# One decoder block on one core: attention pairs laid over 176 weight units, values stationary on column halves, tanh gates, and token halves at two stage ends

### Which function is being tuned?

```python
h = rms_norm(x, norm_mix_pre)
a_qkv, b_q, b_kv, b_gate, c_q, c_k, c_v, m_gate = split(h @ w_in)      # 15664 columns
# A: 3 dilation groups x 8 heads of 64; each group: softmax(q k^T * SCALE + bias) v,
#    the groups summed with weights from softmax of their log-sum-exps
wts = softmax(stack(lses)); o_a = wts[0]*outs[0] + wts[1]*outs[1] + wts[2]*outs[2]
# B: 16 heads of 64; o_cmp from 15 compressed blocks (two small matmuls with gelu), o_sel, o_win
o_b = gates[..., 0]*o_cmp + gates[..., 1]*o_sel + gates[..., 2]*o_win  # gates = sigmoid(b_gate)
# C: 8 heads, two maps each
attn = p[:, 0] - lam * p[:, 1]; o_c = rms_norm(attn @ v, sub_gain) * (1.0 - lam_init)
g = sigmoid(m_gate)
mixed = g[0]*(o_a @ w_branch_a) + g[1]*(o_b @ w_branch_b) + g[2]*(o_c @ w_branch_c)
x = x + rms_norm(mixed @ w_out, norm_mix_post)
h = rms_norm(x, norm_mlp_pre)
x = x + rms_norm(square(relu(h @ w_up)) @ w_down, norm_mlp_post)
```

### What was edited?

- The units of B's and C's projections and of the gates now form one row of 176 slots. Attention pairs stand at slots 0 to 134 of it: A's pairs as soon as A's queries, keys and values are there, B's every third slot, C's every fifth. The transposes of one pair, the value product of another and the scores of a third stand behind one unit.
- Probabilities are divided by their sums (and multiplied by their gates) before they are transposed. A's three groups use one maximum per pair of heads and accumulate in one PSUM bank. C's two maps are subtracted before the transposes, so that a pair has three transposes and three matmuls in place of six and six.
- For A and B, values are stationary (64 columns, the two heads on the two halves of the columns) and the transposed probabilities move, 256 and 128 columns; outputs come out transposed, and only C's are transposed afterwards.
- Gates are tanh on ScalarE alone, with the factor 0.5 taken up in later steps; the gelu likewise.
- The weights of the compression (w1k, w1v) are loaded after the last pair, in place of along B's pairs.
- The last chunk of the output projection and the last of the feed-forward run their last four units for one half of the tokens and then for the other; norm, residual and (after the output projection) the transposes of the first half run meanwhile.

```diff
...
+def attention_pairs():
+    pairs = []
+    for k in range(4):
+        for g in range(3):
+            pairs.append(Pair("a", 9 * k + g, 9 * k + 9 + g, 9 * k + 10 + g, 4 * g + k, 4 * g + k, 8 * g + 2 * k, 1,
+                              k, g == 0, g == 2))
+    for q in range(16):
+        h, br = q // 2, q % 2
+        pairs.append(Pair("b", 38 + 3 * q, 41 + 3 * q, 44 + 3 * q, h, h // 4 + 2 * br, 24 + 2 * h, 1,
+                          4 + h, br == 0, br == 1))
+    for h in range(8):
+        pairs.append(Pair("c", 89 + 5 * h, 94 + 5 * h, 99 + 5 * h, h, h, 40 + h, 0, 12 + h, True, True))
+    return pairs
...
+S_SLOT = {pr.s: p for p, pr in enumerate(PAIRS)}
+T_SLOT = {pr.t: p for p, pr in enumerate(PAIRS)}
+O_SLOT = {pr.o: p for p, pr in enumerate(PAIRS)}
+EXP_SLOT = {(pr.s + 2 if pr.kind == "a" else pr.s): p for p, pr in enumerate(PAIRS)}
+SCALE_SLOT = {(pr.s + 5 if pr.kind == "a" else pr.s + 1): p for p, pr in enumerate(PAIRS)}
...
+C_AT = [2, 3, 5, 7]
+SPLIT_AT = [2, 2, 3, 4, 6, 8, 16, 16, 17, 17]
...
-            sp.wait_ge(sem("gates_made"), c + 1)
+            sp.wait_ge(sem("evac_s"), Pos(S0["gate"] + 2, 2, c).count())
...
+        pool.wait_ge(sem("pv_done"), NPAIR)
+        for dst, src in ((w1k, cmp_k_w1), (w1v, cmp_v_w1)):
+            for i in range(4):
+                pool.dma_start(dst[:, 4 * i:4 * i + 4, :], src.rearrange("l (c p) n -> p (l c) n", p=P)[
+                    :, 4 * i:4 * i + 4, :]).then_inc(sem("w1_loaded"), 16)
...
+        def half_pass(u, n, hi, lo, kc, t, first=0, before=None, free=()):
+            for name, value in free:
+                wait(pe, sem(name), value)
+            tok = slice(t * P, (t + 1) * P)
+            for j in range(first, n):
+                if before and j in before:
+                    before[j]()
+                pe.wait_ge(sem("lo_ready"), (u + j).count(1))
+                slot, c = (u + j).k % RING, kc + UR * j
+                for k in range(UR):
+                    a, b = j == 0 and k == 0, j == n - 1 and k == UR - 1
+                    pe.matmul(ps[:, t, :], hi[:, c + k, tok], w_hi[:, slot, k, :], start=a, stop=False)
+                    pe.matmul(ps[:, t, :], hi[:, c + k, tok], w_lo[:, slot, k, :], start=False, stop=False)
+                    mm = pe.matmul(ps[:, t, :], lo[:, c + k, tok], w_hi[:, slot, k, :], start=False, stop=b)
+                if t == 0 and j == n - 1:
+                    mm.then_inc(sem("half_done"), 1)
+                if t == 1:
+                    mm.then_inc(sem("unit_used"), 1)
...
+        def scores(p):
+            pr = PAIRS[p]
+            for name in ("tevac_v", "tevac_s"):
+                pe.wait_ge(sem(name), {"a": 6, "b": 10, "c": 14}[pr.kind])
+            for d in range(2):
+                wait(pe, sem("logits_ready"), 2 * p + d - 1)
+            q, k = QUERIES[pr.kind], KEYS[pr.kind]
+            half = [slice(0, 64), slice(64, 128)]
+            for d in range(2):
+                pe.matmul(ps[:, 2 + d, 0:P], q[half[d], pr.q_tile, 0:P], k[half[d], pr.k_tile, 0:P],
+                          start=True, stop=True)
+            for d in range(2):
+                pe.matmul(ps[:, 2 + d, P:3 * P], q[half[d], pr.q_tile, P:2 * P], k[half[d], pr.k_tile, :],
+                          start=True, stop=True).then_inc(sem("scores_ready"), 1)
+        def transposes(p):
+            pr = PAIRS[p]
+            pe.wait_ge(sem("tevac_v"), stage_steps(pr.t))
+            pe.wait_ge(sem("tevac_s"), stage_steps(pr.t))
+            pe.wait_ge(sem("probs_ready0"), p + 1)
+            if pr.kind != "c":
+                pe.wait_ge(sem("probs_ready1"), p + 1)
+            for d in range(2) if pr.kind != "c" else (1,):
+                wait(pe, sem(f"pt_copied{d}"), p)
+                m = 2 * p + (d if pr.kind != "c" else 0)
                 for b in range(3):
-                    tr = pe.transpose(ps[:, 4 + j % 2, b * P:(b + 1) * P], logits[:, j % 4, b * P:(b + 1) * P],
-                                      ident[:, :])
...
-            u = Pos(U0["gate"] + CH * it, CH, i)
-            for s in range(-1, CH):
-                if s >= 0:
-                    unit(u + s, s % RING, h_hi, h_lo, UR * s, 0, W, s == 0, s == CH - 1,
-                         gates_free(Pos(it, 1, i)) if s == 0 else None)
-                for j in range(8):
-                    if SCORES_AT[j] + 1 == s:
-                        transposes(j)
-                for j in range(8):
-                    if SCORES_AT[j] + 2 == s:
-                        outputs(j)
-                for j in range(0, 8, 2):
-                    if SCORES_AT[j] == s:
-                        scores(j)
...
+        def outputs(p):
+            pr = PAIRS[p]
+            bank = 6 + pr.out % 2
+            pe.wait_ge(sem("pt_copied1"), p + 1)
+            if pr.first:
+                wait(pe, sem("o_taken"), pr.out - 1)
+            if pr.kind == "c":
+                pt = p_t[:, 2 * (p % 2) + 1, :]
+                pe.matmul(ps[:, bank, 0:P], pt[:, 0:P], value(p, 0, 0), start=True, stop=True)
+                pe.matmul(ps[:, bank, P:2 * P], pt[:, P:2 * P], value(p, 0, 0), start=True, stop=False)
+                mm = pe.matmul(ps[:, bank, P:2 * P], pt[:, 2 * P:3 * P], value(p, 1, 0), start=False, stop=True)
+            else:
+                pe.wait_ge(sem("pt_copied0"), p + 1)
+                if pr.kind == "b":
+                    pe.wait_ge(sem("v_b_copied"), 2)
+                for s in range(2):
+                    for d in range(2):
+                        pt = p_t[:, 2 * (p % 2) + d, :]
+                        mm = pe.matmul(ps[64 * d:64 * d + 64, bank, P * s:2 * P], value(p, s, d),
+                                       pt[:, 0:2 * P] if s == 0 else pt[:, 2 * P:3 * P],
+                                       start=pr.first and s == 0, stop=pr.last and s == 1)
+            mm.then_inc(sem("pv_done"), 1)
...
+        def output_transposes(j):
+            pe.wait_ge(sem("c_ready"), 1)
+            pe.wait_ge(sem("o_taken"), 20)
+            wait(pe, sem("o_split_lo"), j + 1 if j >= 2 else 0)
             for c in range(2):
-                b = 2 * g + c
                 for t in range(2):
-                    src = (o_a[:, 0, t, P * b:P * b + P] if b < 4 else
-                           o_b[:, t, P * (b - 4):P * (b - 3)] if b < 12 else o_c[:, t, P * (b - 12):P * (b - 11)])
...
+        for n in range(NSLOT):
             c, s = divmod(n, CH)
-            unit(Pos(U0["gate"] + 72 + n), s % RING, h_hi, h_lo, UR * s, 0, W, s == 0, s == CH - 1,
-                 gates_free(Pos(9 + c)) if s == 0 else None)
-            for f in pe_steps.get(n, ()):
+            unit(Pos(XS + n), s % RING, h_hi, h_lo, UR * s, 0, B_LAST if c == 3 else W, s == 0, s == CH - 1,
+                 slot_free(c) if s == 0 else None)
+            if n in STAGE_T:
+                late_tiles(n)
+            if n in T_SLOT:
+                transposes(T_SLOT[n])
+            if n in O_SLOT:
+                outputs(O_SLOT[n])
+            if n in S_SLOT:
+                scores(S_SLOT[n])
...
+        u3 = Pos(U0["out"] + 3 * CH)
+        chunk(u3, 4, h_hi, h_lo, 0, 0, free=[[("evac_v", V0["out"] + 5 + t)] for t in range(2)], ends=False)
+        half_pass(u3, CH, h_hi, h_lo, 0, 0, 4)
+        half_pass(u3, CH, h_hi, h_lo, 0, 1, 4, {7: lambda: [mid_pair(0), mid_pair(1)]})
+        def up_first():
+            u = Pos(U0["up0"])
+            for t in range(2):
+                for j in range(4):
+                    pe.wait_ge(sem("h_lo2"), 2 * (4 * t + j) + 2)
+                    pe.wait_ge(sem("lo_ready"), (u + j).count(1))
+                    if j == 0:
+                        pe.wait_ge(sem("evac_v"), V0["up0"] - 1 + t)
+                        pe.wait_ge(sem("evac_s"), S0["up0"] - 1 + t)
+                    for k in range(UR):
+                        kc, tok = UR * j + k, slice(t * P, (t + 1) * P)
+                        pe.matmul(ps[:, t, :], h_hi[:, kc, tok], w_hi[:, j, k, :], start=kc == 0, stop=False)
+                        pe.matmul(ps[:, t, :], h_hi[:, kc, tok], w_lo[:, j, k, :], start=False, stop=False)
+                        mm = pe.matmul(ps[:, t, :], h_lo[:, kc, tok], w_hi[:, j, k, :], start=False, stop=False)
+                    if t == 1:
+                        mm.then_inc(sem("unit_used"), 1)
+                    for n in ({0: [2], 1: [3], 2: [4, 5]}, {0: [6], 1: [7], 2: [8], 3: [9]})[t].get(j, ()):
+                        mid_pair(n)
+            for j in range(4, CH):
+                pe.wait_ge(sem("h_lo2"), 2 * (j + 4) + 2)
+                unit(u + j, j % RING, h_hi, h_lo, UR * j, 0, W, False, j == CH - 1)
+                if j + 2 < CH:
+                    mid_pair(j + 6)
...
+        u3 = Pos(U0["down1"] + 48)
+        chunk(u3, 12, u_hi, u_lo, 0, 0, free=[[("evac_v", V0["down1"] + 5 + t)] for t in range(2)], ends=False)
+        half_pass(u3, 16, u_hi, u_lo, 0, 0, 12)
+        half_pass(u3, 16, u_hi, u_lo, 0, 1, 12)
...
```

(239 more changed lines are left out.)

890 lines of the change are left out of this document (397 added, 493 removed).

### Where does the old version spend its time?

One profiled execution on the slowest core, in us unless ns is written; L12 is line 12 of the kernel. 1 busy time (PEld: TensorE's weight loads), 2 busy tenths in 40 slices (PEclk: granted clock), 3 DMA queues, 4 the chain that ended last, 5 costly groups with the idle time before them and its releaser, 6 DMA issues.

```text
span 1788.8 us, 24627 instructions
## 1 busy us (share of the span) xinstructions
PE 1748.9 (98%) x8363; PEld 1440.4 (81%) x8363; DVE 1052.3 (59%) x1356; ACT 804.6 (45%) x1136; POOL 55.9 (3%) x103
## 2 busy tenths in 40 slices
PE   7999999999999999999999989999999999999997
PEld 6888888887888778877888768888888888888885
DVE  5544446445678977887775456555444455554454
ACT  5444445443545455534343445444434344444442
POOL 0000000000111121100000000000000000000000
PEclk9999999999999999989999989999999999999999
DMA  7666666666557676635976556666555666665663
GB/s 236 189 188 176 192 196 177 186 186 181 160 159 175 163 210 203 182 118 174 320 235 233 189 154 183 184 187 186 189 194 193 191 191 184 186 185 188 193 195 119
DMA packets 168209, 336.78 MB, mean 188 GB/s; under 512 B 11328, under 2 KB 13584, under 8 KB 167616
## 3 DMA queue, kind: packets, MB, share of 16 engines
q1 hardware_dynamic: 162448, 317.17, 58.0%
q0 software_dynamic: 5552, 18.51, 4.2%
q10 hardware_dynamic: 128, 0.03, 0.0%
HBM read 327.18 MB, written 8.49 MB: 188 GB/s over the span
## 4 chain that ended last, share of the span: by engine, by line
PE 92%; DVE 3%; issue 2%; ACT 2%; DMA 0%; DVEq 0%; SPq 0%; ACTq 0%
PE ps L503 28%; PE ps L505 28%; PE ps L504 28%; PE ps L529 2%; PE ps L652 1%; ACT logits L1027 1%; PE ps L675 1%; PE ps L676 1%; PE ps L643 1%; PE ps L674 1%; PE ps L640 1%; DVE w_lo L1182 1%; ACT w_hi L873 1%; DMA raw<-in_w_in_dram 0%; DVE mid L1717 0%
## 5 line engine op out<-in xcount | busy, mean ns | idle before, releaser
L1182 DVE TENSOR_TENSOR w_lo<-raw,w_hi 128x1024 fp32r<-128x1024 f32 x576 | 702.0, 1221 | 621.4 <-ACT w_hi L873 616.7
L873 ACT ACTIVATE w_hi<-raw 128x1024 fp32r<-128x1024 f32 x576 | 608.3, 1058 | 693.2 <-PE ps L505 680.1
L503 PE MATMUL ps<-w_hi,h_hi 128*128 128x512 f32 (+1 forms) x1632 | 650.5, 399 | 5.1 <-DVE h_lo L1248 2.6
L505 PE MATMUL ps<-w_hi,h_lo 128*128 128x512 f32 (+1 forms) x1632 | 636.9, 390 | 0.0
L504 PE MATMUL ps<-w_lo,h_hi 128*128 128x512 f32 (+1 forms) x1632 | 636.6, 390 | 0.0
L503 PEld LDWEIGHTS ps<-w_hi,h_hi 128*128 128x128 f32 x1632 | 308.6, 189 | 81.5 <-issue 10.9
L505 PEld LDWEIGHTS ps<-w_hi,h_lo 128*128 128x128 f32 x1632 | 308.4, 189 | 65.5
L504 PEld LDWEIGHTS ps<-w_lo,h_hi 128*128 128x128 f32 x1632 | 309.1, 189 | 59.1
L503 PE MATMUL ps<-w_hi,u_hi 128*128 128x512 f32 x512 | 199.7, 390 | 0.0
L505 PE MATMUL ps<-w_hi,u_lo 128*128 128x512 f32 x512 | 199.2, 389 | 0.0
L504 PE MATMUL ps<-w_lo,u_hi 128*128 128x512 f32 x512 | 199.2, 389 | 0.0
(11 more groups left out here) (242 smaller groups left out, 934.6 us busy)
## 6 DMA issues: line engine op xcount, KB each, us to landing
raw<-in_w_in_dram SPq DMA_DIRECT2D x240, 512.0 KB, 3.6
raw<-in_w_up_dram SPq DMA_DIRECT2D x128, 512.0 KB, 3.8
raw<-in_w_down_dram SPq DMA_DIRECT2D x128, 512.0 KB, 4.3
raw<-in_w_out_dram SPq DMA_DIRECT2D x32, 512.0 KB, 4.5
bias<-bias_table POOLq DMA_DIRECT2D x72, 128.0 KB, 4.0
raw<-in_w_branch_b_dram SPq DMA_DIRECT2D x16, 512.0 KB, 6.1
raw<-in_w_branch_c_dram SPq DMA_DIRECT2D x16, 512.0 KB, 5.4
gate_dram<-stage SPq DMA_DIRECT2D x12, 512.0 KB, 3.0
```

The lines of the kernel that those rows point to most:

```text
L503: pe.matmul(acc, hi[:, kc + k, tok], w_hi[:, slot, k, 0:cols], start=a, stop=False)
L505: mm = pe.matmul(acc, lo[:, kc + k, tok], w_hi[:, slot, k, 0:cols], start=False, stop=b)
L873: act.activation(w_hi[:, slot, :, :], raw[:, slot, :, :], ACT.Copy).then_inc(sem("hi_ready"), 1)
L1182: dve.tensor_tensor(w_lo[:, slot, :, :], raw[:, slot, :, :], w_hi[:, slot, :, :].bitcast(F32), ALU.subtract).then_inc(sem("lo_ready"), 1)
```

### What were the times without the change?

| | |
|---|---|
| median of three runs | 1785.78 us (1783.44 to 1785.81) |
| profiled execution, its own time | 1790.0 us |
| its span in the trace | 1788.8 us |
| TensorE (PE) busy | 1748.9 us, 98% |
| VectorE (DVE) busy | 1052.3 us, 59% |
| ScalarE (ACT) busy | 804.6 us, 45% |
| TensorE's share of the chain that ended last | 92% |
| VectorE reciprocals of the gates (L1374) | 85.5 us in 60 |
| DMA | 188 GB/s over the span |

### Faster or slower?

The edit saved 1.0% of the run time.

The changed kernel takes 1768.21 us (1766.86 to 1770.19, four runs) against 1785.8 us before (1783.44 to 1790.52): 17.6 us less, a ratio of 0.9895 with a 95% interval of 0.9878 to 0.9911. The forecast was 1745 us, with a range from 1730 to 1763. The direction was right, the size under half of it.

A forecast was written before the change was run, and what follows sets the result against it. TensorE was taken to bound the kernel nearly everywhere, with 92% of the chain of waits. Work 30 + feed-forward start 9 + end 3 + compressed branch 2 - burst 4 = 40 us less, so 1745 us, range 1730 to 1763.

The forecast's parts named there:

- the one for gaps: TensorE's idle time: 9 us gained at the feed-forward's start, 3 at the end, 2 in the compressed branch, 4 lost.
- the burst of compression weights: 4.2 MB of compression weights load in one burst beside the stream: perhaps 4 us lost to starved units.
- the start of the feed-forward: Around it, 7.2 us idle and 6 us lost to a 0.97 clock; halving by tokens should hide most, 9 us.
- The cheaper value product: A and B's value product: eight records in place of twelve, 0.6 us saved for each of 28 pairs, 17 us.
- overlap of the column halves: A and B's value product: column halves should overlap in part, from 0.9 us for eight records; part of the 0.6 us saved.
- C's pairs: C's eight attention pairs drop six records each on TensorE, saving 5.5 us.
- the dropped transposes: C's probabilities and the outputs of A and B drop 48 transposes, at 0.57 us per six, saving 4.6 us.
- fewer interruptions: Weight matmuls after foreign work take 0.31 us in place of 0.23; some 30 fewer interruptions give 3 us.
- its opposite case: In-order ScalarE and VectorE delay weight splits: 176 units waiting 0.3 us lose 53 us, about 1798 us; slower 0.05.
- The end of the kernel: TensorE busy 16.9 of 29 us; half of the last residual goes under the second half, 3 us gained.
- The compressed branch: Shorter waits in the compressed branch give 2 us.

### Why the forecast had the direction and missed the size

The forecast was 40 us less; 17.6 us less were measured, and 1768.21 us lies above the range of 1730 to 1763. The step that failed most is the one for gaps: it charged only 4 us for new waits, the units starved beside the burst of compression weights, and put at nothing the waits of TensorE for PSUM to be emptied at the ends of chunks, which came to about 15 us. The gain at the start of the feed-forward was 3.2 us and not 9. TensorE's own work fell by 24 to 26 us and not 30.

**The cheaper value product (forecast 17 us): right in kind, about 14 us in size, and the main cause of the gain.** With the values stationary and the probabilities moving, the product of a pair in A and B takes eight records in 0.80 us in place of twelve in 1.37 us. That price holds where scores follow the product; in half of the 28 old products a weight matmul followed, and they took 1.26 us (717.45 to 718.71 in the trace before). So against the kernel before it is about 14 us. With the old operands put back and nothing else the kernel took 1784.06 us in place of 1768.21, 15.9 us more; by the traces some 13 us of that are TensorE's work, and the rest fits a lower granted clock in those runs. TensorE bounds the stage, and nearly all of the saved time shows.

**The reason for part of it, overlap of the column halves: not borne out.** At the pitch of the weight matmuls, 0.227 us for 512 columns, four records of 256 and four of 128 columns come to about 4 x 0.113 + 4 x 0.057 = 0.68 us one after the other, an estimate from rows; 0.80 us were measured, and still 0.81 us when neighbours wrote the same half. So the trace shows no overlap. What the rows do show is that 12 records became 8, at 0.10 to 0.11 us each. The Trainium skill, TensorEngine Tiling (Array Packing), section Theoretical Speedup, gives up to 2x for a dimension of at most 64, and its section When to Use Tiling pairs this with a swap of stationary and streaming operand, as was done here. The factor here is 1.37 / 0.80 = 1.71, within that bound, but no run here shows it to come from halves that work at the same time.

**C's pairs, the dropped transposes and fewer interruptions (forecast 5.5 + 4.6 + 3 us): too high by the traces, not tested alone.** A pair of C takes six records in 0.77 us (650.01 to 650.78 in the trace); TensorE runs 192 transposes of probabilities in place of 216, and 16 of outputs in place of 40; 93 units with foreign work behind them became 61. With the value product all of this is at most the 25.6 us by which TensorE's time outside waits fell up to the branch products; about 1.4 us of these belong to the clock (an estimate: half of TensorE's busy time at the lower level, 6.4 us before and 5.0 now), which leaves 24 us where the forecast had 30.

**The ends of chunks: the step that was missing, and the largest miss.** Before, the chunks of the projections, those of the values excepted, changed between two pairs of PSUM banks, and in the gate chunks no pair work stood between the last unit and its evacuation. The change runs all 22 chunks of the 176 slots on one pair of banks and puts pair work at the chunk ends: TensorE waits 11.5 us for the tanh of the gates and 6.6 us for VectorE's evacuations. One wait of 3.0 us on a tanh lies in the burst of compression weights and belongs to that; the other 15.1 us stand where waits of that sort were 1.5 us.

The forecast had this mechanism only as its opposite case, through the splits of weights, which hold TensorE for 0.4 us in all. That the order in the queue causes these waits is shown for part of them: with the second tanh of each gate chunk moved ahead of the pair work in ScalarE's queue, and no other edit, the waits on the tanh fell by 5.9 us and the time by 6.9 us, to 1761.27 us.

The excess fits the clock: after the wait of 2.32 us the weight matmuls took 0.63 us in place of 0.39, the granted clock being 0.91 in those 20 us (the level of 1.2 GHz for part of them) and 1.00 without the wait. Not every such wait is followed by this: with the value product in the order head by head, the same wait of 2.32 us had matmuls of 0.39 us behind it, and those of 0.63 us came behind the wait of 2.07 us. In the changed kernel they also came shortly after a wait of 1.85 us for VectorE's evacuation (granted clock 0.91 from 240 to 260 us). The two stretches cost about 3 us. By the Trainium skill, TensorE: Matmul & The Clock Gate, section What's actually happening, the clock has just these two levels; the trace agrees.

For VectorE's 6.6 us the cause is read from the timeline, and was not tested; nor was a second pair of banks, so how much of the waits it alone would remove stays open. A wait of 2.08 us on the first tanh of a chunk, behind a scaling in ScalarE's queue, was left by that edit. The Trainium skill, TensorEngine Tiling (Array Packing), section PSUM Bottleneck, says that tiling speeds up TensorE but not PSUM evacuation; the trace agrees, since the evacuation of one PSUM half takes ScalarE 0.68 us both with the new value product and with the old one. But the faster product is not what brought the waits: with the old one put back they were 12.3 us on the tanh.

**The burst of compression weights (forecast a loss of 4 us): right in size.** Without these 4.2 MB the kernel took 1764.44 us, 3.8 us less, and the idle 3.4 us of TensorE between 700 and 730 us were gone. The forecast expected starved units. TensorE waited mainly for a tanh instead: in the burst a store of gates took 8.6 us to land, the tanh that reuses its tile waited for it, and then came a table load of 1.28 us. Starved splits held TensorE for 0.4 us.

**The start of the feed-forward (forecast 9 us): 3.2 us.** The forecast added 7.2 us of idle time and 6 us by the mean clock of 0.97 over 200 us. The two overlap: much of the low clock fell in the idle time itself. The cost at half speed was mainly that of the first twelve weight matmuls, 5.24 us (1059.93 to 1065.17) in place of 2.7. The loss was thus about 10 us and not 13. And the split by token halves does not hide it: TensorE still waits 5.2 us, now in six short waits on VectorE's residuals and low parts, none over 1.4 us, and its transposes interrupt the weight stream more often. The clock stays at 1.00 in this execution; in the profiled one without the compression weights it was 0.83 between 1040 and 1050 us, so the gain here can differ from one execution to the next.

**The end of the kernel (forecast 3 us): 3.1 us, right.** Half of the last residual, 2.74 of 5.39 us, now runs under the second half's matmuls.

**The compressed branch (forecast 2 us): 3.9 us of waits, and some of the clock.** The waits of 2.7 and 1.2 us are both gone, and so are 3.6 us on exponentials. The forecast had no term for the clock here: over the last 84.4 us ahead of the branch products it was granted at 0.92 before and at 0.98 in the changed kernel. Before, weight matmuls of 0.63 us followed the wait of 2.7 us, and again a row of 32 matmuls of 30 columns; now they follow only that row. At half speed this is 4 to 5 us less lost, an estimate from the two windows and the idle time in them, and more than pays for the 3 us lost at the ends of chunks.

In sum, by the two traces, up to the branch products: 24 us of work and 1.4 us of clock gained, 12.0 us more of waits (some 20.5 us of new ones, of which the ends of chunks are 15.1, against 7.5 us of old ones gone and 1.5 us at the old chunk ends), makes 13.6 us. The feed-forward's start and the end bring 6.3 us more, 19.9 us between the profiled executions, where the medians are 17.6 us apart.

### What carries over to other kernels?

Where TensorE bounds a stage, count its records: the small ones of this kernel cost about 0.1 us each, so the operand order with fewer records won, and nearly the whole saving showed. But before spreading foreign work over more slots, look at every slot where an accumulator must be emptied before the next start: the evacuation has to stand first in the queue of its engine, ahead of whatever the other work puts there, which took away half of the waits on the tanh here and 6.9 us of the time. A second pair of banks for the next chunk might do the same; that was not tried. And do not add an idle time and the low clock beside it: take the clock's cost only from matmuls that ran at the lower level.

### What was not expected of the hardware?

Matmuls on alternating column halves (64 columns each, float32) ran no faster than on the same half, 0.80 and 0.81 us for a pair. A wait of 2.32 us was followed by weight matmuls at 0.63 us in place of 0.39, so that such a wait can cost more than its length; in another execution the same wait was followed by matmuls of 0.39 us.
